# The running sum of squares moved to GpSimd, and the last sixteen stores split over two queues

## The diff under test

GpSimd does the additions of the squares to the running sum, with a semaphore of its own, and whoever waited for a sum on VectorE's semaphore waits on that one. VectorE's part, which ran one step late, goes away. Of the last block's sixteen stores, those of odd tiles are issued by ScalarE, after its last activation, and those of even tiles by SyncE as before.

```diff
@@ tensor program
                     if j == 3 and bk > 0:
-                        pe.wait_ge(*d_p.at(("sum", bk - 1, 15)))
+                        pe.wait_ge(*p_g.at(("sum", bk - 1, 15)))
...
-            pe.wait_ge(*d_p.at(("sum", 2, 14)))
+            pe.wait_ge(*p_g.at(("sum", 2, 14)))
             mm(ps[:, 0, 0:n], onesf, hac3[:, c0:c0 + n], True, False)
@@ scalar program
                     if j >= 3:
-                        ac.wait_ge(*d_p.at(("sum", bk, j - 2)))
+                        ac.wait_ge(*p_g.at(("sum", bk, j - 2)))
                     elif bk:
-                        ac.wait_ge(*d_p.at(("sum", bk - 1, 13 + j)))
+                        ac.wait_ge(*p_g.at(("sum", bk - 1, 16 - j)))
                     act(sqc[j % 2][:, 0:n], hd, AF.Square).then_inc(*a_p.mark(("sq", g)))
...
             final_rstd(2, 1)
+            c0, n = GB[2]
+            for g in range(33, 48, 2):
+                j = g % 16
+                ac.wait_ge(*d_p.at(("y", g)))
+                ac.dma_start(out=y_d[j, :, c0:c0 + n], in_=h[:, j, c0:c0 + n]).then_inc(*y_tail[j % 4 // 2].mark(g, 16))
@@ vector program
-            def add_square_p(g):
-                bk, j = g // 16, g % 16
-                c0, n = GB[bk]
-                if j:
-                    ac_ = hac3[:, c0:c0 + n]
-                    ve.wait_ge(*a_p.at(("sq", g)))
-                    if j > 1:
-                        ve.wait_ge(*d_p.at(("sum", bk, j - 1)))
-                    tt(ac_, ac_, sqc[j % 2][:, 0:n], ALU.add).then_inc(*d_p.mark(("sum", bk, j)))
...
-                if g == 47:
-                    add_square_p(lastc.pop(0))
...
-                if lastc:
-                    add_square_p(lastc.pop(0))
-                if g < 47:
-                    lastc.append(g)
@@ gpsimd program
+            for g in range(47):
+                bk, j = g // 16, g % 16
+                c0, n = GB[bk]
+                if j:
+                    total = hac3[:, c0:c0 + n]
+                    pl.wait_ge(*a_p.at(("sq", g)))
+                    if j > 1:
+                        pl.wait_ge(*p_g.at(("sum", bk, j - 1)))
+                    pl.tensor_tensor(out=total, in0=total, in1=sqc[j % 2][:, 0:n], op=ALU.add).then_inc(*p_g.mark(("sum", bk, j)))
@@ sync program
-            for g in range(48):
+            for g in list(range(32)) + list(range(32, 48, 2)):
...
             for i in range(4):
-                sp.wait_ge(*y_out[i].at(44 + i))
+                sp.wait_ge(*y_out[i].at(44 + i if i % 2 == 0 else 28 + i))
+            for i in range(2):
+                sp.wait_ge(*y_tail[i].at(45 + 2 * i))
```

More of the change, by code:

```diff
@@ L272, in build @@
         y_out = [sig("y_stored%d" % i) for i in range(4)]
+        y_tail = [sig("y_last_stored%d" % i) for i in range(2)]
         pe_k = sig("pe_keys_and_norms")
@@ L300, in build @@
         p_f = sig("pool_ffn")
+        p_g = sig("pool_gate")
         def used(n, s, key):
@@ L1537, in final_scale @@
                 ts2(rffn[:, c0:c0 + n], ps[:, b, 0:n], 1.0 / D, EPS, ALU.mult, ALU.add).then_inc(*d_p.mark(("rstd", bk, again)))
-            def add_square_p(g):
-                bk, j = g // 16, g % 16
-                c0, n = GB[bk]
-                if j:
-                    ac_ = hac3[:, c0:c0 + n]
-                    ve.wait_ge(*a_p.at(("sq", g)))
-                    if j > 1:
-                        ve.wait_ge(*d_p.at(("sum", bk, j - 1)))
-                    tt(ac_, ac_, sqc[j % 2][:, 0:n], ALU.add).then_inc(*d_p.mark(("sum", bk, j)))
             fin = []
-            lastc = []
             def store_ready(g):
```

## The program it belongs to

```python
    h = h + conv_glu_ffn(rms_norm(h, g_ffn[i]), w_up[i], conv_w[i], conv_b[i], w_down[i])
    # per-layer input embedding, gated by the residual stream
    gate = jax.nn.sigmoid(rms_norm(h, g_ple[i]) @ w_ple_gate[i])   # 2048 x 2048
    h = h + (p[i] @ w_ple_up[i]) * gate                            # 256 x 2048
return rms_norm(h, g_final)
```

## Where the time went without the edit

| | |
|---|---|
| median of 3 runs | 1976.82 us |
| lowest of them | 1973.64 us |
| profiled execution, its own time | 1978.5 us |
| profiled execution, span of the slowest core (core 2) | 1976.9 us |
| spans of the eight cores | 1969.5 to 1976.9 us |
| TensorE matmul busy | 1886.5 us (95%) |
| VectorE busy | 1000.9 us (51%) |
| ScalarE busy | 751.2 us (38%) |
| GpSimd busy | 183.9 us (9%) |

### Its profile

The page is one execution under the profiler, slowest core; times in us unless marked ns, Lnnn a source line. Parts: engine busy times, 40 slices in busy tenths (PEclk is TensorE's granted clock), DMA queues, the critical chain, the costliest instruction groups (busy, mean ns, idle before and its releaser), DMA issues.

```text
span 1976.9 us, 32955 instructions; the slowest of 8 cores (1969.5 to 1976.9 us)
## 1 busy us (share of the span) xinstructions
PE 1886.5 (95%) x11946; PEld 1094.2 (55%) x12002; DVE 1000.9 (51%) x1388; ACT 751.2 (38%) x1070; POOL 183.9 (9%) x281
## 2 busy tenths in 40 slices
PE   4999999998889999999999999999999999999996
PEld 1444455564445555566666644666644666644565
DVE  3654331235655545555666611566631466644677
ACT  4623111107887777764222200222200122233665
POOL 5610000000000000000000000000000000001000
PEclk9999999999999999999999999999999999999998
DMA  9762254271004445466444444444444464444613
GB/s 217 223 149 43 28 106 70 49 129 44 30 4 103 85 79 97 77 121 110 76 75 75 71 80 77 79 78 77 73 72 81 76 108 77 71 73 82 115 45 127
DMA packets 63741, 170.55 MB, mean 86 GB/s; under 512 B 10080, under 2 KB 24672, under 8 KB 63456
## 3 DMA queue, kind: packets, MB, share of 16 engines
q0 software_dynamic: 34992, 125.58, 38.3%
q1 hardware_dynamic: 28448, 42.59, 7.0%
q10 hardware_dynamic: 144, 0.26, 0.1%
HBM read 279.29 MB, written 8.39 MB: 146 GB/s over the span
## 4 chain that ended last, share of the span: by engine, by line
PE 80%; DVE 7%; ACT 5%; issue 4%; DMA 3%; SPq 0%; DVEq 0%; POOL 0%; ACTq 0%; POOLq 0%
PE ps L377 80%; ACT big L807 5%; DVE big L1084 4%; DVE big L1096 2%; DMA big<-xo 2%; DMA big<-xa 1%; DVE big L1087 0%; DMA big<-big 0%; ACT L807 0%; SPq L1676 0%; POOL big L1628 0%; DVE big L1093 0%; SPq L1724 0%; ACTq L948 0%; SPq L1667 0%
## 5 line engine op out<-in xcount | busy, mean ns | idle before, releaser
L377 PE MATMUL ps<-big 128*128 128x342 bf16 (+4 forms) x11946 | 1886.5, 325 | 78.7 <-ACT big L807 29.4
L377 PEld LDWEIGHTS ps<-big 128*128 128x128 bf16 (+1 forms) x12002 | 1094.2, 98 | 870.3 <-issue 157.1
L807 ACT ACTIVATE big<-big 128x1024 f32<-128x1024 f32 (+9 forms) x574 | 427.5, 764 | 873.3 <-DVE big L1084 680.7
L1084 DVE TENSOR_TENSOR big<-big 128x342 bf16<-128x342 f32 (+8 forms) x470 | 308.7, 679 | 153.1 <-ACT big L807 126.1
L1087 DVE SCALAR_TENSOR_TENSOR big<-big 128x1024 f32<-128x1024 f32 (+1 forms) x228 | 258.4, 1133 | 214.0 <-ACT big L807 204.4
L807 ACT ACTIVATE big<-ps 128x684 bf16<-128x684 f32 (+1 forms) x432 | 292.5, 709 | 150.0 <-PE ps L377 133.0
L1084 DVE TENSOR_TENSOR big<-ps,big 128x1026 f32<-128x1026 f32 (+7 forms) x271 | 214.5, 809 | 242.9 <-PE ps L377 229.7
L1084 DVE TENSOR_TENSOR big<-big,ps 128x342 f32<-128x342 f32 (+1 forms) x96 | 82.9, 866 | 245.5 <-PE ps L377 237.9
L1619 POOL DMA_DIRECT2D big<-wup x88 | 46.5, 528 | 544.1 <-PE ps L377 509.9
L807 ACT ACTIVATE big<-ps,big 128x512 bf16<-128x512 f32 x50 | 34.2, 686 | 139.0 <-PE ps L377 139.0
L1619 POOL DMA_DIRECT2D big<-wo x48 | 25.4, 529 | 456.1 <-PE ps L377 438.0
(11 more groups left out here) (25 smaller groups left out, 54.6 us busy)
## 6 DMA issues: line engine op xcount, KB each, us to landing
big<-wup POOLq DMA_DIRECT2D x88, 512.0 KB, 5.0
big<-wo POOLq DMA_DIRECT2D x48, 512.0 KB, 6.0
big<-wdn POOLq DMA_DIRECT2D x32, 480.0 KB, 4.9
big<-xa SPq DMA_DIRECT2D x24, 512.0 KB, 5.1
big<-xo SPq DMA_DIRECT2D x16, 512.0 KB, 11.1
big<-wg POOLq DMA_DIRECT2D x16, 512.0 KB, 13.7
big<-wdn POOLq DMA_DIRECT2D x16, 448.0 KB, 4.7
y<-big SPq DMA_DIRECT2D x32, 192.0 KB, 1.9
```

The source lines that it names most:

```text
L377: return pe.matmul(out, lhsT=lhsT, rhs=rhs, start=start, stop=stop)
L807: return ac.activation(out=out, in_=in_, func=func, **kw)
L1084: return ve.tensor_tensor(out=out, in0=a, in1=b, op=op)
```

## On the chip

The kernel needs nearly the same time, 0.18% less.

| | before | after |
|---|---|---|
| median of 20 runs each | 1977.41 us | 1973.78 us |
| lowest | 1973.64 us | 1971.73 us |
| profiled execution, span of the slowest core | 1976.9 us (core 2) | 1970.9 us (core 0) |
| VectorE busy | 1000.9 us | 985.5 us |
| GpSimd busy | 183.9 us | 227.7 us |

The medians also hold executions in which the cores of one die ran at a lower clock; the ratio leaves them out: 0.9982 of the time before, 95% interval 0.9973 to 0.999. That is 3.6 us less (1977.4 x 0.0018), within 1.98 and 5.3 us: a small gain, well under 2%.

A forecast was written before the change was run, and what follows sets the result against it. TensorE was taken to bound the 384-column blocks, VectorE the last block, and one queue's issue the last stores. Gains of 2 + 1.8 = 3.8 us took 1976.8 to 1973 us, range 1968.5 to 1977.5.

The forecast's parts named there:

- TensorE bounds the wide blocks: Gate stage, blocks 384 columns wide: TensorE is busy all the time, so freeing VectorE there gives nothing.
- the 110 us of the prediction: Gate stage at the kernel's end: the change was said to act only there, in the last 110 us or so.
- the sum: End of the kernel: gains of 2 us from VectorE and 1.8 us from the stores, 3.8 us in all.
- In the last block VectorE is behind: Last block, 256 columns: VectorE some 4.7 us behind TensorE; one operation of five less gains 2 us.
- The price of a step: Last block: five VectorE operations of about 0.42 us a step; one less leaves about 1.7, under TensorE's about 1.9.
- The remaining chain: Last step: two VectorE operations, sigmoid, two more, square, add, norm remain; 2 us of the 4.7 gained.
- One queue's issue is the limit by 2.8 us: Last stores: issue takes 7.9 us, scalings 5.46; two queues need 380 GB/s for about 5.5 us, 1.8 us counted.
- GpSimd's addition is under the step: Gate stage: additions up to 1.7 us at 256 columns, 2.6 at 384, under steps of 1.9 and 2.9.
- the 0.1 us in each step that the prediction feared: Last block: shared memory access may slow VectorE's operations; 0.1 us on each step would eat 1.6 us.
- The strong way to slower: Gate stage: a GpSimd addition takes about 4 us, 47 steps grow by over 1 us, 2030 us; slower, chance 0.02.
- both terms: End of the kernel: 2 us from VectorE's lag in the last block, 1.8 us from two store queues.
- the first term: Last block: 2 us gained of the 4.7 us by which VectorE is behind TensorE.

## Looking back

### Why the prediction was right

The main cause is VectorE's backlog behind TensorE at the end: with one operation less in each step it was gone at the last step, and the first of the last scalings came 7.25 us after TensorE's last product instead of 9.43. The second cause is the issue of the last stores, split over two queues: 8.43 us from the first scaling to the end instead of 9.95. Together that is 3.7 us; the time fell by 3.6.

**TensorE bounds the wide blocks, so relief there gives nothing: right.** TensorE's products between its stop in the second block of 384 columns and that in the last block take 43.9 us before and after. With GpSimd's additions in the last block only, nearly the whole gain stays: 7.42 us from TensorE's last product to the first of the last scalings, where the full change has 7.25 and the kernel before 9.43. What was overlooked is 0.18 us at TensorE's stop in the last block, which was 0.81 us long instead of 0.99. The stage is also longer than the 110 us of the prediction, about 150 (TensorE's first product of 384 columns starts at 1827 us); nothing in the sum hangs on that.

**In the last block VectorE is behind, and one operation less lets it catch up; 2 us of the 4.7 us between TensorE's last product and the norm product are gained: right, but not for the reason given for the backlog.** This is 2.2 of the 3.7 us. The first norm product came 1.8 us earlier and the first scaling 2.2 us earlier, counted from the last product; with the additions moved and the stores left as they were, the way was 7.29 us. The prediction called VectorE the fuller engine of the block, with 4.69 and 4.79 us busy in 5; but TensorE was busy for 5.00 us of the same 5. A step took TensorE 1.98 us and VectorE 2.00, so VectorE fell back by only some 0.2 us in the last ten steps. It had inherited the other 1.8 or so from the fourth step of the block, where it sat idle for 1.64 us until ScalarE had computed the norm of the block before and had loaded its tables for the sigmoid (1.28 us). The forecast came out all the same, because what it needs is a step shorter than TensorE's, whatever the age of the backlog: with 1.78 us in a step VectorE made up 1.9 us in ten steps and had caught up at the last one, with nothing to spare. The price of a step was also argued too simply: one of VectorE's five operations scales a tile of the previous block and is 384 columns wide, about 0.55 us and not 0.42. The remaining chain was taken to run through the sum of the squares. In fact ScalarE holds it: square and scaling of the last tile but one, a load of the activation tables of 1.28 us, then the last square, for which the second norm product waits. The square of the last tile but one starts when VectorE has that tile ready: 3.54 us after TensorE's last product before, 1.39 us after it with the change, 2.15 us earlier.

**One queue's issue is the limit by 2.8 us, and two queues give 1.8 of it: right in kind, 0.3 us too much.** With the stores alone on two queues the stretch from the first scaling to the end fell from 9.95 to 8.45 us, by 1.5. The estimate let the stores move at 380 GB/s; the DMA engines, busy for 90% of the time or more, moved 340.

**GpSimd's addition is under the step, but may lengthen the chain and slow VectorE: half of it happened, and neither cost time.** The addition took 1.00 us at 384 columns and 0.73 at 256, less than half of the 2.6 and 1.7 that were estimated from the older operation by doubling it. It does hold the first norm product by 0.98 us, but without any additions the second norm product, which ends the sum, came only 0.05 us earlier. It also slows VectorE: operations with both inputs in SBUF took 503 ns instead of 423 in the last block, and a step took 1.78 us where it took 1.67 with every addition left out. That is the 0.1 us in each step that the prediction feared, but it did not eat 1.6 us: with every addition left out the time was the same (0.9985 of before against 0.9982) and the first scaling came only 0.09 us earlier, since VectorE has caught up at the last step either way. The strong way to slower, a GpSimd addition of 4 us, was far off.

The time therefore came out where it was forecast because both terms were read from waits at the end of the chain, and not from the 44 operations taken from VectorE: its busy time fell by 15 us, and the kernel gained 2.2 us by them. That the sum is so close, 3.8 against 3.7 us, is in part luck: the first term was 0.2 us too small and the second 0.3 us too large. The stated range, 1968.5 to 1977.5 us, is no test either, as it holds the time before; the test is in the two stretches.

### What to carry to other kernels

Work taken from an engine is worth what that engine is behind at the point where the chain leaves it, not its busy time; look for the last product of the engine that leads and count how long the follower goes on. Then compare their steps, to see whether the backlog grows through the block (here by 0.02 us in a step) or was inherited from one stop at its start (here some 1.8 us), in which case mending the stop is another way to the same gain, untried here. Before a series of stores is split over two queues, set the issue time against the transfer time at full rate: the gain ends where the DMA engines are full. Two executions are compared by stretches that start at an event of the same core; the interval of the whole time was 1.98 to 5.3 us for an effect of 3.6, while the stretches up to the second norm product agreed to some hundredths of a microsecond between the cores, and those behind it to 0.4.

### What the runs showed of the hardware

GpSimd and VectorE get in each other's way in SBUF, but mildly here. VectorE's operations in a stretch of 1.8 us of the last block after the change, by the view of one tensor's instructions (duration in ns min/median/max, first and last start):

```profile
L1093 DVE TENSOR_TENSOR big<-ps,big x4: 408/411/412, 1948.1 to 1950.2; 128x256 f32<-128x256 f32 x4
L1093 DVE TENSOR_TENSOR big<-big x2: 537/542/547, 1948.9 to 1949.4; 128x256 f32<-128x256 f32 x1, 128x384 f32<-128x384 f32 x1
```

The operation of 256 columns with both inputs in SBUF started at 1948.93, while GpSimd was adding (1948.46 to 1949.19), and took about 0.54 us instead of 0.42. The one of 384 columns beside it started after the addition had ended and took 0.55, as without GpSimd (a mean of 555 ns before). The Trainium skill, "GPSIMD Engine Reference", section Specifications, says that GpSimd's SBUF interfaces are shared with VectorE and that instructions with two SBUF inputs contend; the trace agrees, since only those grew. The Trainium skill, "SBUF — State Buffer", section Who interferes with whom, calls the port pair that the two engines share an exclusive lock, and says for VectorE's two-port modes that whoever issues first has it for the whole instruction. Taken over to two SBUF inputs, by an estimate, that would hold this operation up by the 0.26 us that the addition still ran; the trace shows 0.12, though GpSimd's spans in the profile are rough.

TensorE's clock fell during the wait at the end. Windows of the kernel before, core 2, then after, core 0 (stretch, its length, busy time and count per engine, granted clock, DMA share, GB/s):

```profile
1959.50:1962.10 2.60, 0.00 (x0) 0.00 (x0) 2.50 (x8) 1.91 (x5) 0.00 (x0) 0.94 0.22 79
1962.10:1963.40 1.30, 1.19 (x2) 0.50 (x2) 1.20 (x4) 1.29 (x2) 0.00 (x0) 0.50 0.42 151
```

```profile
1958.20:1959.00 0.80, 0.67 (x2) 0.30 (x2) 0.80 (x3) 0.80 (x1) 0.00 (x0) 1.00 0.48 168
1959.70:1960.90 1.20, 1.12 (x2) 0.44 (x2) 0.56 (x2) 0.50 (x1) 0.00 (x0) 0.55 0.93 339
```

Before, TensorE had been idle for 4.70 us when its first norm product came, the clock was at 0.50 (1.2 GHz), and the product took 1.19 us. After, it had been idle for 2.88 us, the clock was at 1.00 (2.4 GHz), and the same product took 0.67 us; then the clock fell, and the second one took 1.12 us at a mean of 0.55. The 0.52 us saved on the first product are not part of the gain: in both kernels the second product then waits for ScalarE (0.63 and 0.83 us). What the second product saves does reach the scaling. Before, it took 1.19 us on all eight cores and the first scaling came 2.91 us after its start; after, the clock fell only during it on four of the cores. On core 4 it took 0.82 us at a mean clock of 0.73, and the scaling came 2.55 us after its start. The median of the eight moved by 0.03 us only, from 2.91 to 2.88.
